# Sums in all rows and roots by logarithm and exponential in the norms of a delta rule

**Profiler page.** The page is one execution under the profiler, slowest core; times in us unless marked ns, Lnnn a source line. Parts: engine busy times, 40 slices in busy tenths (PEclk is TensorE's granted clock), DMA queues, the critical chain, the costliest instruction groups (busy, mean ns, idle before and its releaser), DMA issues.

```text
span 1465.9 us, 18063 instructions
## 1 busy us (share of the span) xinstructions
PE 1389.5 (95%) x7371; PEld 1127.4 (77%) x7371; DVE 737.1 (50%) x1365; ACT 567.8 (39%) x866; POOL 67.4 (5%) x88
## 2 busy tenths in 40 slices
PE   5999998998999999999998989889899999999998
PEld 3678876886878888888886878778787777777787
DVE  3477544743554333333436584665553555555552
ACT  4452224221333222222324636265323555556431
POOL 3003001400000000000000000000000000000000
PEclk9999998998999999999999999999999999999999
DMA  9243234221623333333332424243234233232401
GB/s 359 76 130 101 87 101 129 87 79 39 222 64 101 101 90 97 101 92 93 93 103 72 117 68 119 76 127 91 67 94 128 81 87 101 72 87 86 157 39 50
DMA packets 215948, 148.99 MB, mean 102 GB/s; under 512 B 8101, under 2 KB 202898, under 8 KB 215354
## 3 DMA queue, kind: packets, MB, share of 16 engines
q1 hardware_dynamic: 210544, 133.48, 30.8%
q10 hardware_dynamic: 5322, 14.36, 2.7%
HBM read 144.07 MB, written 3.75 MB: 101 GB/s over the span
## 4 chain that ended last, share of the span: by engine, by line
PE 77%; DVE 11%; ACT 6%; issue 2%; SPq 2%; DMA 2%; ACTq 0%; POOL 0%; DVEq 0%
PE bank L847 21%; PE bank L849 20%; PE bank L848 20%; DVE w_lo L1682 2%; ACT w_hi L1245 2%; PE bank L1154 2%; PE bank L1134 2%; PE bank L1143 1%; PE bank L1013 1%; PE bank L1009 1%; PE bank L996 1%; PE bank L1180 1%; PE bank L1178 1%; PE bank L1179 1%; SPq L786 1%
## 5 line engine op out<-in xcount | busy, mean ns | idle before, releaser
L1682 DVE TENSOR_TENSOR w_lo<-raw,w_hi 128x1024 fp32r<-128x1024 f32 (+2 forms) x194 | 235.7, 1219 | 372.2 <-ACT w_hi L1245 370.9
L847 PE MATMUL bank<-a_hi,w_hi 128*128 128x512 f32 (+2 forms) x744 | 299.3, 402 | 6.0 <-DVE a_lo L1672 3.1
L848 PE MATMUL bank<-a_lo,w_hi 128*128 128x512 f32 (+2 forms) x744 | 292.5, 393 | 0.0
L849 PE MATMUL bank<-a_hi,w_lo 128*128 128x512 f32 (+2 forms) x744 | 292.5, 393 | 0.0
L847 PE MATMUL bank<-b_hi,w_hi 128*128 128x512 f32 x616 | 248.9, 404 | 10.0 <-DVE b_lo L1668 4.9
L849 PE MATMUL bank<-b_hi,w_lo 128*128 128x512 f32 x616 | 242.5, 394 | 0.0
L848 PE MATMUL bank<-b_lo,w_hi 128*128 128x512 f32 x616 | 242.1, 393 | 0.0
L1245 ACT ACTIVATE w_hi<-raw 128x1024 fp32r<-128x1024 f32 (+2 forms) x194 | 200.1, 1035 | 87.8 <-PE bank L849 73.4
L847 PEld LDWEIGHTS bank<-a_hi,w_hi 128*128 128x128 f32 (+2 forms) x744 | 140.2, 189 | 41.3 <-issue 10.8
L849 PEld LDWEIGHTS bank<-a_hi,w_lo 128*128 128x128 f32 (+2 forms) x744 | 140.0, 188 | 31.5
L848 PEld LDWEIGHTS bank<-a_lo,w_hi 128*128 128x128 f32 (+2 forms) x744 | 140.4, 189 | 28.4
(11 more groups left out here) (366 smaller groups left out, 1716.2 us busy)
## 6 DMA issues: line engine op xcount, KB each, us to landing
raw<-in_w_in SPq DMA_DIRECT2D x100, 512.0 KB, 3.7
raw<-in_w_ada SPq DMA_DIRECT2D x24, 512.0 KB, 4.2
raw<-in_w_gate SPq DMA_DIRECT2D x22, 512.0 KB, 3.7
raw<-in_w_up SPq DMA_DIRECT2D x22, 512.0 KB, 3.6
early<-in_w_ada SPq DMA_DIRECT2D x16, 512.0 KB, 10.4
raw<-in_w_down SPq DMA_DIRECT2D x16, 448.0 KB, 3.4
raw<-in_w_out SPq DMA_DIRECT2D x8, 512.0 KB, 4.1
late<-in_w_ada SPq DMA_DIRECT2D x8, 512.0 KB, 8.9
```

The costliest lines, as they stand in the source:

```text
L847: mm(o, hi_k, x_hi, start=t.start and first_k, stop=False)
L848: mm(o, hi_k, x_lo, start=False, stop=False)
L849: last = mm(o, lo_k, x_hi, start=False, stop=t.stop and last_k)
L1682: tt(w_lo[s][:, 0:size], raw[s][:, 0:size], w_hi[q][:, 0:size].bitcast(F32), ALU.subtract).then_inc(ev("w_split"), 1)
```

**Timings so far.**

| what | value |
|---|---|
| median time | 1473.36 us |
| profiled execution, its time / its span | 1467.12 us / 1465.9 us |
| TensorE busy, share of the span | 1389.5 us, 95% |
| VectorE busy | 737.1 us, 50% |
| ScalarE busy | 567.8 us, 39% |
| GpSimd busy | 67.4 us, 5% |
| norms of q and k, first pair / second pair | near 95 to 112 us / 241 to 260 us |
| norm of the output, first / second pair | near 221 to 236 us / 351 to 363 us |
| VectorE busy between 105 and 115 us | 9.60 us |
| longest waits of TensorE, 93 to 378 us: for ada_row (ScalarE) | 8.3 us in 2 |
| for b_lo (VectorE) | 3.6 us in 2 |
| for g_kb (VectorE) | 1.2 us in 1 |

**Task.**

```python
def l2_normalize(x):
    x32 = x.astype(jnp.float32)
    return x32 * lax.rsqrt(jnp.sum(x32 * x32, axis=-1, keepdims=True) + L2_EPS)
...
    o = gated_delta_rule_chunked(l2_normalize(q), l2_normalize(k), v, g, beta)
    o = rms_norm(o, gdn_norm_w) * jax.nn.silu(z.astype(jnp.float32))
```

**Change tried.** The sums of squares multiply by the full 128x128 block of ones instead of one column of it, over all 512 tokens at once, so the sum lies in every partition. ScalarE then takes Ln with the epsilon as bias, and Exp with a scale of -0.5, on 128x512, written to the SBUF tiles that held the squares. The steps on GpSimd, the small means on VectorE and the spreading transposes on TensorE are gone. In the plan the product with the roots of the first head of a pair stands one quantum later.

```diff
-    out = both("g_rows") + both("g_silu") + [7] + both("g_sum")[:1] + [2] + both("g_sum")[1:] + both("g_decay")
-    out += [6] + both("g_spread")[:1] + [1] + both("g_spread")[1:] + [5]
+    out = both("g_rows") + both("g_silu") + [7] + both("g_sum")[:1] + [2] + both("g_sum")[1:]
+    out += both("g_ln") + both("g_root") + both("g_decay")
+    out += [7] + both("g_spread") + [5]
...
-    return out + both("g_osq") + [1] + both("g_osum")[:1] + [1] + both("g_osum")[1:] + [4] + both("g_ospread") + [1]
+    out += both("g_osq") + [1] + both("g_osum")[:1] + [1] + both("g_osum")[1:]
+    return out + both("g_oln") + both("g_oroot") + [4] + both("g_ospread") + [1]
...
         def step_g_sum(h):                      # TensorE
...
-                for t in range(NT):
-                    ins = mm(A[:, j * NT + t:j * NT + t + 1], sq[:, cc(t)], ones[:, 0:1], start=True, stop=True)
-            ins.then_inc(ev("g_sums"), 1)
-
-        def step_g_spread(h):
-            sl, A, B = slot_of(h)
-            pe.wait_ge("g_rstd", h + 1)
-            for j, b_ in enumerate((A, B)):
-                for t in range(NT):
-                    o = (2 + j) * NT + t
-                    ins = turn(b_[:, cc(t)], gnorm[sl][:, o:o + 1].broadcast_to([P, P]), ident[:])
-                ins.then_inc(ev("g_spread"), 1)
+                mm((A, B)[j][:], ones[:], sq[:], start=True, stop=True).then_inc(ev("g_sums"), 1)
...
         def step_g_osum(h):                     # TensorE
             sl, A, B = slot_of(h)
             pe.wait_ge("o_sq", h + 1)
-            for t in range(NT):
-                ins = mm(A[:, t:t + 1], M0[sl][:, cc(t)], ones[:, 0:1], start=True, stop=True)
-            ins.then_inc(ev("o_sums"), 1)
-
-        def step_g_ospread(h):
-            sl, A, B = slot_of(h)
-            pe.wait_ge("o_rstd", h + 1)
-            for t in range(NT):
-                ins = turn(A[:, cc(t)], gnorm[sl][:, 2 * NT + t:2 * NT + t + 1].broadcast_to([P, P]), ident[:])
-            ins.then_inc(ev("o_spread"), 1)
+            mm(A[:], ones[:], M0[sl][:], start=True, stop=True).then_inc(ev("o_sums"), 1)
...
+        def step_g_ln(h):                       # ScalarE
+
+            sl, A, B = h % 2, bank[2 + 2 * (h % 2)], bank[3 + 2 * (h % 2)]
+            for j, (src, dst) in enumerate(((A, M0[sl]), (B, Yc[sl]))):
+                act.wait_ge("g_sums", 2 * h + j + 1)
+                do(dst[:], src[:], ACT.Ln, bias=eps_col[:]).then_inc(ev("g_ln"), 1)
+
+        def step_g_root(h):
+            act.wait_ge("g_ln", 2 * h + 2)
+            for dst in (Yc[h % 2], M0[h % 2]):
+                do(dst[:], dst[:], ACT.Exp, scale=-0.5).then_inc(ev("g_root"), 1)
+
+        def step_g_oln(h):
+            act.wait_ge("o_sums", h + 1)
+            do(M0[h % 2][:], bank[2 + 2 * (h % 2)][:], ACT.Ln, bias=eps_col[:], scale=1.0 / P).then_inc(ev("o_ln"), 1)
+
+        def step_g_oroot(h):
+            act.wait_ge("o_ln", h + 1)
+            do(M0[h % 2][:], M0[h % 2][:], ACT.Exp, scale=-0.5).then_inc(ev("o_root"), 1)
...
         def step_g_spread(h):                   # VectorE
...
-            dve.wait_ge("g_spread", 2 * h + 2)
-            tt(kT[sl][:], kT[sl][:], B[:], ALU.mult).then_inc(ev("qk_unit"), 1)
-            stt(qT[sl][:], qT[sl][:], float(P) ** -0.5, A[:], ALU.mult, ALU.mult).then_inc(ev("qk_unit"), 1)
+            dve.wait_ge("g_root", 2 * h + 2)
+            tt(kT[sl][:], kT[sl][:], Yc[sl][:], ALU.mult).then_inc(ev("qk_unit"), 1)
+            stt(qT[sl][:], qT[sl][:], float(P) ** -0.5, M0[sl][:], ALU.mult, ALU.mult).then_inc(ev("qk_unit"), 1)
...
         def step_g_ospread(h):                  # VectorE
...
-            dve.wait_ge("o_spread", h + 1)
+            dve.wait_ge("o_root", h + 1)
             dve.wait_ge("z_silu", h + 1)
-            tt(sz[sl][:], sz[sl][:], A[:], ALU.mult).then_inc(ev("o_scaled"), 1)
+            tt(sz[sl][:], sz[sl][:], M0[sl][:], ALU.mult).then_inc(ev("o_scaled"), 1)
```

More of the change, by code:

```diff
@@ L68 @@
             "hidden": ("xT_ready", KD), "ssm_part": ("sc_y", HG), "att_val": ("sc_u", HG), "m_val": ("sc_conv", HG),
-            "inv_sum": ("g_mean", HG), "neg_max": ("o_mean", HG), "out_scaled": ("cols", 3), "nf_mean": ("skip_rows", 1),
+            "out_scaled": ("cols", 3), "nf_mean": ("skip_rows", 1),
             "out_ready": ("neg_rates", 1), "prob": ("rates", 2), "prob_kept": ("cact", 1), "v_kept": ("ab_beta", 1)}
-    INPUT = {"levels": ("consts", 10), "squared": ("x_sq", NT), "mean": ("x_mean", 1), "rstd_col": ("x_rstd", 1), "out_mean": ("x_mean", 3), "out_rstd": ("x_rstd", 3),
+    INPUT = {"levels": ("consts", 11), "squared": ("x_sq", NT), "mean": ("x_mean", 1), "rstd_col": ("x_rstd", 1), "out_mean": ("x_mean", 3), "out_rstd": ("x_rstd", 3),
              "scaled": ("x_scaled", NT), "sums": ("xr_turned", KD), "a_rounded": ("xr", KD)}
@@ L472, in program @@
     rowc = mem.take("rowc", [P, 8])
+    eps_col = mem.take("eps_col", [P, 1])
     mem = Memory(nc, (mem.at + LINE - 1) // LINE * LINE, nc.sbuf_usable_end)
@@ L526, in program @@
     vn, St0, St1 = (two(n, (P, P)) for n in ("vn", "St0", "St1"))
-    glast, gbe, gnorm = two("glast", (P, NT)), two("gbe", (P, NT)), two("gnorm", (P, 4 * NT))
+    glast, gbe = two("glast", (P, NT)), two("gbe", (P, NT))
     Xf, XT, qd, kbt, WT, eg, DTs, LTt, ATt, Us = kT, vT, qT, kb, kb, gB, bB, bB, DTi, vb
@@ L1197, in tensor_engine @@
                 "ada_turn": step_ada_turn, "norm_sum": step_norm_sum, "norm_spread": step_norm_spread, "nf_sum": step_nf_sum,
-                "nf_spread": step_nf_spread, "ab_turn": step_ab_turn, "g_sum": step_g_sum, "g_spread": step_g_spread,
+                "nf_spread": step_nf_spread, "ab_turn": step_ab_turn, "g_sum": step_g_sum,
                 "g_kk": step_g_kk, "g_turn": step_g_turn, "g_start": step_g_start, "g_y": step_g_y,
                 "g_z": step_g_z, "g_uw": step_g_uw, "g_ws": step_g_ws, "g_state": step_g_state, "g_osum": step_g_osum,
-                "g_ospread": step_g_ospread, "dt_turn": step_dt_turn, "s_turn": step_s_turn, "s_kv": step_s_kv, "s_y": step_s_y, "s_sum": step_s_sum, "s_spread": step_s_spread, "t_v": step_t_v,
+                "dt_turn": step_dt_turn, "s_turn": step_s_turn, "s_kv": step_s_kv, "s_y": step_s_y, "s_sum": step_s_sum, "s_spread": step_s_spread, "t_v": step_t_v,
                 "t_score": step_t_score, "t_turn": step_t_turn, "t_pv": step_t_pv, "out_mm": step_out_mm,
@@ L1554, in scalar_engine @@
                 "dt_sp3": step_dt_sp3, "dt_scan": step_dt_scan, "evac": step_evac, "g_rows": step_g_rows, "gates_back": step_gates_back, "g_silu": step_g_silu,
+                "g_ln": step_g_ln, "g_root": step_g_root, "g_oln": step_g_oln, "g_oroot": step_g_oroot,
                 "g_decay": step_g_decay, "g_y": step_g_y, "g_uw": step_g_uw,
@@ L1821, in step_evac @@
                 rest_of(m_lo[:, i, :], mval[:], m_hi[:, i, :], "m_rounded", i + 1, "m_out")
-        def step_g_sum(h):
-            dve.wait_ge("g_sums", h + 1)
-            ts(gnorm[h % 2][:, 0:2 * NT], bank[2 + 2 * (h % 2)][:, 0:2 * NT], 1.0, L2_EPS, ALU.mult, ALU.add).then_inc(ev("g_mean"), 1)
         def step_g_decay(h):
             sl = h % 2
+            dve.wait_ge("gate_cols", 1)
             dve.wait_ge(f"g_rows_in{sl}", 32 * (h // 2 + 1))
@@ L1903, in step_g_state @@
             ins.then_inc(ev("state"), 1)
-        def step_g_osum(h):
-            dve.wait_ge("o_sums", h + 1)
-            ts(gnorm[h % 2][:, 0:NT], bank[2 + 2 * (h % 2)][:, 0:NT], 1.0 / P, RMS_EPS, ALU.mult, ALU.add).then_inc(ev("o_mean"), 1)
         def step_g_ospread(h):
             sl, A, B = h % 2, bank[2 + 2 * (h % 2)], bank[3 + 2 * (h % 2)]
-            dve.wait_ge("o_spread", h + 1)
+            dve.wait_ge("o_root", h + 1)
             dve.wait_ge("z_silu", h + 1)
-            tt(sz[sl][:], sz[sl][:], A[:], ALU.mult).then_inc(ev("o_scaled"), 1)
+            tt(sz[sl][:], sz[sl][:], M0[sl][:], ALU.mult).then_inc(ev("o_scaled"), 1)
             dve.wait_ge("o_scaled", h + 1)
@@ L2059, in vector_engine @@
                 "dt_sp2": step_dt_sp2, "dt_scan": step_dt_scan, "dt_turn": step_dt_turn,
-                "conv": step_conv, "evac": step_evac, "g_sum": step_g_sum, "g_spread": step_g_spread, "g_decay": step_g_decay,
+                "conv": step_conv, "evac": step_evac, "g_spread": step_g_spread, "g_decay": step_g_decay,
                 "g_kk": step_g_kk, "g_turn": step_g_turn, "g_start": step_g_start, "g_z": step_g_z,
-                "g_ws": step_g_ws, "g_state": step_g_state, "g_osum": step_g_osum, "g_ospread": step_g_ospread,
+                "g_ws": step_g_ws, "g_state": step_g_state, "g_ospread": step_g_ospread,
                 "s_turn": step_s_turn, "s_ends": step_s_ends, "s_decays": step_s_decays, "s_mix": step_s_mix, "s_kv": step_s_kv,
@@ L2066, in vector_engine @@
                 "out_scale": step_out_scale, "out_root": step_out_root, "out": step_out}
-    FILLS, CONSTS = 6, 10
+    FILLS, CONSTS = 7, 11
     DT_ONES = 4
@@ L2088, in step_consts @@
```

(3 more changed lines are left out.)

**Effect.** Change in run time: +0.38%.

The changed kernel took 1477.49 us (median of six runs, 1476.58 to 1480.35) against 1472.33 us for the kernel before, measured again beside it: a ratio of 1.0038, with a 95% interval of 1.0023 to 1.0054. That is about 5.2 us slower. The profiled execution after has a span of 1475.2 us, that of before 1465.9 us. These two single executions lie 9.3 us apart, further than the medians, so the profile is used for where time went, and the medians for how much.

A forecast was written before the change was run, and what follows sets the result against it. TensorE was taken as the fullest engine, with VectorE's in-order program often ending last. Terms +2.7 + 0.5 - 1 - 1 gave about +1 us: 1474 us, range 1468 to 1479.5.

The forecast's parts named there:

- the first pair: First two heads: weight rounding 3 us later lands on the chain, about +2.7 us; TensorE's saving turns into waiting.
- the likeliest case: Whole kernel: about +1 us, 1474 us; time within 0.3% of before, chance 0.55.
- TensorE's sums: Three sums of a head stay about 0.85 us each; twelve transposes, about 1.2 us a head, go: nearly 5 us.
- separate tables: ScalarE: Ln, Exp and a return to Silu counted as separate table loads of 1.28 us.
- the second pair: Second two heads: the same delay eats about 2 us of slack and TensorE's saving, 0 to +1 us.
- the term for the clock: Granted clock 0.50 from 246 to 252 us; full-width sums may avoid it, worth 2.5 us, counted as 1 us gained.
- between the pairs: End of the first pair: TensorE idles 6 us behind ScalarE either way, 0.
- the end of the second pair: Roots come about 1 us earlier without the spread in TensorE's queue, where TensorE waits for them: -1 us.

The follow-up runs named there:

- the first four experiments: Against the changed kernel: VectorE's root products earlier, 1467.29 us; no table switch, 1469.32; Ln and Exp on 8 columns, 1469.88; output norm put back, 1479.25.

**Why the prediction was right for the first pair and low in its size.**

The prediction said 1474 us, about +1 us, in a range of 1468 to 1479.5 us, and gave slower by over 0.3% a chance of 0.23. The change made the kernel slower by 5.2 us (1477.49 against 1472.33 us, ratio 1.0038, interval 1.0023 to 1.0054). The range held the time; the likeliest case was too favourable.

**The main cause.** The logarithms and exponentials of the norms of q and k stand on ScalarE in front of the decays and of the next weight rounding. The rounding comes about 3 us later, and VectorE, in its fixed order, does the weight subtraction that needs it before it makes the unit vectors (queries and keys times their roots). TensorE then waits 8.0 us for the scaled keys, where it did not wait before, and runs part of what follows at half the full clock. With nothing changed but VectorE's order, so that the unit vectors stand in front of that subtraction, this wait was gone and the kernel took 1467.3 us, a ratio of 0.9982 (0.9971 to 0.9992) to the kernel before, some 8 us below the changed one. The same move in the kernel before gave 1.0009 (0.9989 to 1.0029). With the norms of q and k changed and the output norm as before the kernel took 1479.3 us, ratio 1.0061.

**Right: TensorE's sums.** Sums over full width were forecast to take as long as four one-column products, so that TensorE keeps the time of the transposes, nearly 5 us over four heads. The sums did: 1.02 against 1.03 us. The saving shows where nothing waits behind it, in the kernel with the unit vectors early: in the first pair TensorE comes from its first sum to the product of the keys in 15.38 us instead of 17.14, at full clock in both. In the changed kernel it is spent in waiting.

**Right: separate tables.** Ln and Exp were counted as two loads of 1.28 us because another place of the kernel, a softplus, loads both. The trace has a load in front of each block of logarithms and each block of exponentials. The Trainium skill, page "ScalarE: Activation LUTs", section "Table sets: the hidden batching unit", lists a set that holds both and counts one load for Ln followed by Exp. This trace disagrees: two loads, each with 1283 ns, in every one of the four places, and so the measurement decides. By the page's rule this kernel would have had four loads fewer; with both passes made exponentials (the roots are then not the reference's), and thus without those four loads, it took 1469.3 us.

**Right: the first pair.** It was to lose 2.7 us, with TensorE's saving turned into waiting. From its first sum to the transposes of the second head's g_M the two profiled executions differ by 2.87 us. The wait of 1.56 us at the first head's keys takes just the saving; waits of 1.23 us at the second head's keys and 1.37 us at the next scaled keys make up most of the loss.

**Wrong: the second pair.** The step set the same 3 us delay against about 2 us of slack and TensorE's saving, "0 to +1", and took off 1 us more for a clock that no longer falls behind the sums. As far as the product of the keys the first part held: counted from the pair's first sum, the rounding started 2.9 us later (12.80 instead of 9.94 us) and the product only 0.22 us later (16.97 instead of 16.75 us). The clock did stay up behind the sums (1.00 against 0.50 from 246 to 252 us), and TensorE was ready for the product 4.95 us sooner than before. But VectorE set the product's start, so that whatever TensorE gained, in transposes or in clock, only made it wait longer: 5.17 us. Behind that wait the clock was 0.50 from 263 to 268 us, and from the start of the product to the next transposes it took 8.32 instead of 5.75 us. Without the wait, in the kernel with the unit vectors early, it was 6.09 us. So the term for the clock had the wrong sign: counted as a gain of 1 us, it came out as a loss of about 2.6 us behind the wait, nearly all of the 2.80 us that the pair lost. The Trainium skill, page "TensorE: Matmul & The Clock Gate", section "What's actually happening", says that the idle engine is the throttled one and that activity releases it; by that rule the trace agrees, with half clock right behind the wait. The trace of the kernel before has the clock at 0.50 from 246 to 252 us with TensorE busy for all 6.00 us, which that sentence does not explain.

**Wrong: between the pairs, "0".** From those transposes of the first pair to the first sum of the second 2.34 us were lost. Of these 1.27 us lie ahead of the place at the pair's end where TensorE idles for a row from ScalarE (111.17 us instead of 109.90 to the end of that idle time); the granted clock from 126 to 140 us is 0.88 and not 1.00. With the norms of q and k changed alone it is 111.24 us; in the other five kernels, where the new wait for the keys is shorter or absent, it is 109.86 to 109.97. So this part belongs to the full delay of the norms of q and k. The other 1.07 us lie behind that idle time (6.91 us instead of 5.84). The idle time itself is longer with the changed output norm, 7.1 us instead of 6.2, but that is not the reason: with the output norm changed alone TensorE idled 7.1 us and then took 5.76 us, with the norms of q and k alone 6.2 and 6.82 us. Over the eight kernels these same dense products follow the clock, from 5.76 us at 0.75 to 6.91 us at 0.61. Why the clock differs there stays open.

**Right: the end of the second pair.** It was to gain 1 us and gained 0.82 between the marks. From the first sum of the output norm to the last mark it is 10.97 or 10.98 us in the three kernels with the full new output norm and 11.57 or 11.58 us in the three with the old one, 0.6 us. With the output norm alone changed the kernel took 1471.1 us, ratio 1.0003 (0.9991 to 1.0014), so that this part is too small to be seen in the time.

The terms were thus +2.7 for the first pair, 0 between the pairs, +0.5 and -1 for the second pair with its clock, and -1 for the end, where the marks show +2.87, +2.34, +2.80 and -0.82 in one pair of executions, which adds to 7.2 us. The medians show 5.2 us. Single executions differ by that much: the changed kernel's ran from 1476.58 to 1480.35 us, and those of the kernel before, beside the first four experiments, from 1467.20 to 1476.42 us. That the measured time lies in the range owes something to the range's width, as two of its terms missed by over 2 us each in the same direction.

**Which part of ScalarE's work.** With all loads kept and the passes cut to 8 of 512 columns (the norms are then incomplete) the kernel took 1469.9 us (ratio 0.9992); with full passes and no switch between them 1469.3 us (0.9987). By the ratios each recovers the whole loss, though the rounding came only 2.1 and 1.53 us sooner, of about 3 us. Neither the passes nor the loads are the cause alone: it is their sum in front of the rounding. What was saved came back more than once, through shorter waits (4.0 and 4.9 us for the scaled keys instead of 8.0) and a clock that stayed up longer, and in part in the output norm, which both kernels shortened too; how much of the time is whose was not separated.

**What to carry to other kernels.**

When work moves to an engine that has time to spare, follow its queue and not only the data: find what stands behind the new work, which other engine takes that up, and what the other engine has in line behind it. A product that is ready should not stand behind one that waits for another engine; here the reordering of one in-order program was worth 8 us, more than the change had cost, and made the changed kernel 0.2% faster than the one before. Savings on an engine that then waits are not to be added to the sum, nor is a better clock in front of a wait.

**What the runs showed of the hardware that was not expected.**

- Ln and Exp, each in a block of two or four activations back to back, had a table load of 1283 ns in front of each block. The first of the two ran largely while ScalarE had to wait for the sums anyway in the norms of the output (it starts at 225.57 us, the sum ends at 226.25, the first logarithm follows at 226.87), the second never did.
- A wait of TensorE can cost more than its length. In the second pair 5.17 us of idling were followed by eight small products that took 2.07 us instead of 1.16, and the stretch from the first of them to the next transposes was 8.3 us instead of 5.8. In the kernel without that wait they took 1.16 us.
- Full-width sums in place of one-column sums went with a granted clock of 1.00 behind them instead of 0.50, and in the kernel with the unit vectors made early it stayed at 1.00 from 250 to 260 us. The one kernel with one-column sums of q and k that was profiled with another output norm had 0.54 from 246 to 252 us, and the one with another order of VectorE 0.72. That the width of the sums sets the clock is not shown apart from what else differs in these kernels.
